# Which rows of the expert sum VectorE takes: one of two beside the first front's last stages, one of four in the attention's turns that hold a choice piece

## The chip, the cores and the metric

The kernel runs on one core of one Trainium2 chip. The metric is the device time of one execution in microseconds, as the median of the timed runs. Beside it stands one profiled execution, from which every row of the trace comes.

## The reference, cut to what matters

One decoder layer over 1024 tokens of width 1024: a mixer (latent attention with 8 heads beside a short convolution), a cross-attention with 256 memory tokens, and an expert layer (PEER), each added to the stream `h`. The change touches the way in which the expert layer's last sum is shared out:

```python
def peer_ffn(hn, w_pq, sub_keys, u_experts, v_experts):
    ...                       # product keys choose 8 x 16 experts of 16384 for each token
    def block(args):
        xb, eb, gb = args
        u_sel = jnp.take(u_experts, eb, axis=0)
        a = jax.nn.gelu(jnp.einsum('td,thkd->thk', xb, u_sel)) * gb
        v_sel = jnp.take(v_experts, eb, axis=0)
        return jnp.einsum('thk,thkd->td', a, v_sel)
```

For each token and each of its 128 experts a row of u is multiplied with the token, and a row of v, times a weight, is added to the token's output.

## The kernel before

The tokens lie in 8 blocks of 128. A block's experts are worked through as 128 "rows", in 64 pairs: row n is one gather by GpSimd (line 755) of 128 experts, one for each token, each with its u and its v row side by side (1 MB in all), into one of 8 slots `rows`. There are 1024 rows and 512 pairs. Row n then passes:

1. VectorE multiplies its u half with `hn` and sums (`product`, line 1731), into `dots`.
2. ScalarE makes the gelu (line 795) and the weight (line 799).
3. The weighted v half is added to the block's output by one of two engines. If `OWNED[n]`, ScalarE makes a diagonal matrix of the weights (line 806) and TensorE multiplies it with the v half, two products that the trace shows as four records (line 1130), into two PSUM banks that are VectorE's to read at the block's end (line 1716). If not, VectorE adds it to `acc_v` in one instruction (`add_row`, line 1742).
4. The gather of row n + 8 into the same slot waits for the engine that summed row n.

Beside the rows run four "fronts", g = 0 to 3, of two blocks each: everything of the layer that comes ahead of the experts. A front is written out by hand as a list of stages (`STAGES`), and each engine's program has the stages in the same order. Between its steps an engine takes "units" of row work from a generator (`take(work, n)`), so many for a stage as `ROOMS` says. In its unit p VectorE makes the products of rows 2p and 2p + 1 and then adds row 2p - 1 if that is its own; TensorE, in its unit p, sums those of rows 2p - 2 and 2p - 1 that are its own; ScalarE makes the weights and diagonals of 2p and 2p + 1. So the odd row of pair p - 1 is added in unit p. Each engine works in order.

Front 0 runs alone up to about 290 us; from there its last stages are run with units 0 to 12 between them. Front 1 starts in unit 13. After front 3 (unit 371) only row work is left. The stage `head` is the attention: 20 turns, 0 to 19, of one unit each, units 51 to 70 in front 1, 165 to 184 in front 2 and 292 to 311 in front 3. In turn i TensorE makes the scores of head-block i (line 1329, 1331, the mask 1333), turns the probabilities of i - 3 (line 1345), takes its unit of row work, and weighs the values of i - 4 (line 1358). VectorE takes the maximum (line 1913), ScalarE the exponent (line 905) and the copy `probT` (line 916). Turns 16 to 19 have no new scores.

The choice of the experts (top-k and its index arithmetic) is VectorE's, cut into pieces of some microseconds (`piece`), one in a unit, for such units as `row_work` names.

VectorE has the rows with n modulo 4 = 3 always. In a "halved" pair it has the odd row in any case, so one row of two. Before, the halved pairs are those whose odd row falls into the stages `HALVED` of fronts 1 to 3, of which `head` is one:

```python
HALVED = ("head", "wo", "pT", "cb", "nT", "pq", "ps")
...
OWNED = [n % ROWS_A_TURN < OWN and not (n // 2 in HALVED_PAIRS and n % 2) for n in range(ROWS)]
```

(`ROWS_A_TURN` is 4 and `OWN` is 3.) `OWN_BEFORE` and `ADDED_BEFORE` count both kinds and give the waits their numbers. The weights' chunks come through a ring of 4 buffers `wbuf`, loaded by SyncE, each when the products with the chunk four before it are done.

Of the kernel before, what the change touches and what calls it, by code (L numbers as in the profile page):

```python
# [18 lines left out]
BLOCKS = SEQ // P  # L19
# [25 lines left out]
HB = 2  # L45
# [15 lines left out]
BLOCK_PAIRS = EXPERTS // 2  # L61
# [6 lines left out]
LEAD = 16  # L68
# [10 lines left out]
FIRST_UNITS = 13  # L79
# [9 lines left out]
HALVED = ("head", "wo", "pT", "cb", "nT", "pq", "ps")  # L89


def halved_pairs():
    pairs, unit = set(), FIRST_UNITS
    for g in range(1, NG):
        for stage, jobs in STAGES:
            n = jobs * ROOMS[g][stage]
            if stage in HALVED:
                pairs.update(range(unit - 1, unit + n - 1))
            unit += n
    return pairs  # L100


HALVED_PAIRS = halved_pairs()
ROWS = SEQ * EXPERTS // P

# [2037 lines left out]
```

How the kernel before makes its waits and increments, by code:

```python
        def filled(eng, part, stage, i):  # L509
            eng.wait_ge(bank_set, JOB[part, stage, i] + 1)
# [1 line left out]
        def emptied(eng, part, stage, i):  # L513
            n = JOB[part, stage, i]
            eng.wait_ge(act_out if EMPTIER[n] == "A" else dve_out, COUNT[n])
# [14 lines left out]
        def chunk_in(eng, no):  # L531
            eng.wait_ge(w_in[no % WRING], CHUNK_IN[no])
# [46 lines left out]
            def released(no):  # L579
                last = CHUNK_LAST[no - WRING]
                if not isinstance(last, tuple):
                    sp.wait_ge(bank_set, last + 1)
                elif last[0] == "late":
                    sp.wait_ge(late_set, last[1] + 1)
                elif last[0] == "score":
                    sp.wait_ge(score_set, last[1] + 1)
                else:
                    sp.wait_ge(weigh_set, last[1] + 1)
# [6 lines left out]
            def load_head(g, hd):  # L596
                n = g * HB
                if hd < HRING:
                    released(chunk_no(g, C_HEAD + hd // 2))
                else:
                    sp.wait_ge(score_set, g * HH + HB * (hd - HRING + 1))
                sp.dma_start(head_keys(g, hd)[:, 0:n * P], keys_d[hd, :, 0:n * P]).then_inc(key_in[hd % HRING], 16)
                if hd < HRING:
                    released(chunk_no(g, C_HEAD + 2))
                else:
                    sp.wait_ge(weigh_set, g * HH + HB * (hd - HRING + 1))
                sp.dma_start(head_vals(g, hd)[:, 0:n * VDIM], vals_d[hd, :, 0:n, :].rearrange("p b d -> p (b d)"))\
```

## Time and profile before

| | before |
|---|---|
| median of 3 timed runs | 3232.66 us (3222.03 to 3233.22) |
| the profiled execution, its own time | 3230.31 us |
| its span, first to last instruction | 3228.5 us |
| mean granted clock of TensorE | 0.917 |
| TensorE busy with products | 2592.5 us (80%) |
| VectorE busy | 2284.8 us (71%) |
| ScalarE busy | 1360.1 us (42%) |
| GpSimd busy | 1206.9 us (37%) |
| moved by DMA | 1242 MB, mean 385 GB/s |
| rows summed by VectorE, by TensorE | 341, 683 |
| share of the chain of waits | DMA 38%, TensorE 30%, VectorE 15% |

Busy shares are means over stages with different limits. The chain of waits is the work that ended last, followed back from the end; what stands on it in a stage is what a change there has to shorten or will lengthen. Of TensorE's time a part goes at a granted clock of 0.5, which is its level of 1.2 GHz; 1.0 is 2.4 GHz.

### The profile page before, as it was taken

What the parts mean: (1) busy time and instruction counts of PE and PEld (TensorE: products, weight loads), DVE (VectorE), ACT (ScalarE), POOL (GpSimd) and SP (SyncE); (2) the same over time, 40 slices, a digit from 0 to 9 for tenths busy, and PEclk for the clock granted to TensorE, in tenths of its full rate; (3) what the DMA queues carried; (4) which work ended last, traced back from release to release, by engine and by line L of the source; (5) the groups of instructions that cost most, each with busy time, mean ns of one, the idle gap of its engine ahead of it and who ended that gap; (6) DMA issues with size and microseconds to landing.
All of it is one profiled execution on the core that took longest, in us unless ns stands there. A gap on an engine that the chain in (4) does not pass through costs nothing.

```text
span 3228.5 us, 29822 instructions
## 1 busy us (share of the span) xinstructions
PE 2592.5 (80%) x8412; PEld 1463.7 (45%) x8412; DVE 2284.8 (71%) x4811; ACT 1360.1 (42%) x3649; POOL 1206.9 (37%) x1051
## 2 busy tenths in 40 slices
PE   8998899778887888877887888887988666666666
PEld 7666566344544554544544454553545222222222
DVE  1324778777668676887768767888677877687765
ACT  1222534673533434853533434773443433333333
POOL 0001343433433434343434434334344444444443
PEclk9999999889989999898999999888999898989888
DMA  5455999999999999999999999999999999999998
GB/s 223 162 202 206 350 412 419 412 412 390 416 390 419 391 416 408 401 393 394 420 418 421 403 420 401 391 385 396 404 417 420 421 416 421 421 413 410 421 421 335
DMA packets 189237, 1242.22 MB, mean 385 GB/s; under 512 B 22032, under 2 KB 31248, under 8 KB 44176
## 3 DMA queue, kind: packets, MB, share of 16 engines
q0 software_dynamic: 147456, 1073.81, 81.5%
q1 hardware_dynamic: 40464, 162.32, 12.9%
q10 hardware_dynamic: 1152, 4.19, 0.3%
q8 instruction: 67, 1.10, 0.1%
q14 instruction: 98, 0.80, 0.1%
HBM read 1225.82 MB, written 18.61 MB: 385 GB/s over the span
## 4 chain that ended last, share of the span: by engine, by line
DMA 38%; PE 30%; DVE 15%; ACT 6%; issue 5%; POOL 3%; DVEq 2%; ACTq 1%; SPq 0%; POOLq 0%
DMA rows<-in_experts,idx 38%; PE ps L1130 11%; PE ps L1166 8%; DVE rows L1731 4%; DVE acc_v L1742 4%; POOL rows L755 3%; PE ps L1152 2%; ACT L905 1%; PE ps L1189 1%; PE ps L1203 1%; PE ps L1358 1%; PE ps L1113 1%; ACT probs L905 1%; PE ps L1411 1%; PE ps L1329 1%
## 5 line engine op out<-in xcount | busy, mean ns | idle before, releaser
L755 POOL DMA_INDIRECT rows<-in_experts,idx x1024 | 1203.1, 1175 | 1996.2 <-PE ps L1130 965.7
L1130 PE MATMUL ps<-rows,diag 128*128 128x512 f32 x2732 | 1439.3, 664 | 466.1 <-ACT diag L806 439.9
L1731 DVE CUSTOM_DVE_ANT_0 rows<-rows,hn 128x1024 f32<-128x1024 f32 x1024 | 1235.7, 1223 | 606.8 <-DMA rows<-in_experts,idx 586.3
L1130 PEld LDWEIGHTS ps<-rows,diag 128*128 128x128 f32 x2732 | 544.1, 210 | 1173.1 <-ACT diag L806 653.8
L795 ACT ACTIVATE gelu<-dots 128x1 f32<-128x1 f32 x1024 | 206.7, 202 | 1381.5 <-DVE dots L1731 1364.3
L1166 PE MATMUL ps<-T,wbuf 128*128 128x256 f32 x1920 | 459.1, 392 | 34.4 <-DVE T L1800 12.5
L1166 PEld LDWEIGHTS ps<-T,wbuf 128*128 128x128 f32 x1920 | 376.4, 197 | 146.4 <-issue 59.8
L1742 DVE SCALAR_TENSOR_TENSOR acc_v<-rows,weight,acc_v 128x1024 f32<-128x1024 f32 x341 | 436.9, 1281 | 0.6 <-ACT weight L799 0.6
L799 ACT ACTIVATE weight<-gelu,gate 128x1 f32<-128x1 f32 x1024 | 301.7, 295 | 74.0 <-issue 2.4
L806 ACT ACTIVATE diag<-ident,weight 128x128 f32<-128x128 f32 x683 | 274.3, 402 | 59.4 <-PE ps L1130 2.7
L1152 PE MATMUL ps<-wbuf,T 128*128 128x512 f32 x416 | 192.3, 604 | 9.2 <-issue 6.8
L795 ACT ACT_TABLE_LOAD x104 | 133.4, 1283 | 1.8
L1152 PEld LDWEIGHTS ps<-wbuf,T 128*128 128x128 f32 x416 | 80.4, 195 | 111.2 <-issue 107.3
L1329 PE MATMUL ps<-wbuf,qT 96*128 96x256 f32 (+1 forms) x128 | 58.4, 562 | 41.6 <-ACT probs L905 41.5
L1913 DVE TENSOR_REDUCE nmx<-ps 128x1 f32<-128x128 f32 (+3 forms) x64 | 48.2, 754 | 53.4 <-PE ps L1333 53.4
L1731 DVE DVE_READ_ACCUMULATOR2_ANT dots<- 128x1 f32 x1024 | 83.5, 82 | 0.0
L1358 PEld LDWEIGHTS ps<-wbuf,probT 128*128 128x128 f32 x384 | 51.3, 195 | 28.2 <-issue 27.3
L905 ACT ACT_TABLE_LOAD x48 | 61.6, 1283 | 0.9
L916 ACT COPY probT<-ps 128x512 f32<-128x512 f32 (+2 forms) x96 | 44.9, 468 | 37.6 <-PE ps L1345 37.3
L1345 PE MATMUL ps<-ident,probs 128*128 128x128 f32 x288 | 49.8, 284 | 12.7 <-ACT probT L916 12.7
L1329 PEld LDWEIGHTS ps<-wbuf,qT 96*128 96x128 f32 x128 | 23.2, 207 | 65.6 <-issue 43.8
L1358 PE MATMUL ps<-wbuf,probT 128*128 128x64 f32 x384 | 49.1, 272 | 2.9 <-ACT osq L924 2.9
(221 smaller groups left out, 1974.6 us busy)
## 6 DMA issues: line engine op xcount, KB each, us to landing
wbuf<-in_w_conv SPq DMA_DIRECT2D x24, 1024.0 KB, 10.2
wbuf<-in_w_o SPq DMA_DIRECT2D x16, 1024.0 KB, 10.7
wbuf<-in_w_pq SPq DMA_DIRECT2D x16, 1024.0 KB, 9.7
rows<-in_experts,idx POOLq DMA_INDIRECT x1024, 13.0
wbuf<-cross_a SPq DMA_DIRECT2D x12, 1024.0 KB, 12.1
wbuf<-cross_b SPq DMA_DIRECT2D x12, 1024.0 KB, 9.2
wbuf<-in_w_cq SPq DMA_DIRECT2D x8, 768.0 KB, 10.7
wbuf<-in_w_ckvr SPq DMA_DIRECT2D x8, 576.0 KB, 13.1
```

Of the source, the lines that this page charges most:

```text
L755: pool.indirect_dma_start(out=rows[n % RR][:], out_offset=None, in_=w["experts"][:, :], in_offset=bass.IndirectOffsetOnAxis(ap=idx[:, b % ...
L795: act.activation(gelu[:, p % 4, r:r + 1], dots[:, p % 4, r:r + 1], ACT.Gelu_apprx_tanh)
L799: act.activation(weight[:, p % 4, r:r + 1], gelu[:, p % 4, r:r + 1], ACT.Copy, scale=gate[:, b % 2, k:k + 1]).then_inc(av_set, 1)
L806: act.activation(diag[:, m % DIAGS, :], ident[:], ACT.Copy, scale=weight[:, p % 4, r:r + 1]).then_inc(diag_set, 1)
L905: act.activation(probs[:, i % 3, 0:n], head_scores(i, n), ACT.Exp, bias=nmx[:, i % 4:i % 4 + 1], accum_out=rsum[:, i % HB, i // HB:i // HB ...
L1130: mm = pe.matmul(ps[:, 6 + half, :], diag[:, m % DIAGS, :], rows[n % RR][:, D + half * HALFC:D + (half + 1) * HALFC], start=(k == 0), stop ...
L1152: mm = pe.matmul(dst, src[:, 4 * q + k, tokens(b)], first_xo(c + q - C_XO, k) if early(g, c) else chunk(chunk_no(g, c + q))[:, k * HALFC:( ...
L1166: mm = pe.matmul(dst[:, m * GT:(m + 1) * GT], chunk(chunk_no(g, c + q))[:, k * width + col:k * width + col + P], T[:, 4 * q + k, :], start ...
L1329: pe.matmul(dst[:, c:c + m], qT[:, hd, tokens(b)], head_keys(g, hd)[:, c:c + m], start=True, stop=True, skip_group_check=True)
L1358: mm = pe.matmul(ps[:, 5, i % 8 * VDIM:(i % 8 + 1) * VDIM], probT[:, i % 2, k * P:(k + 1) * P], v, start=(k == 0), stop=(k == blocks - 1))
L1731: dve.tensor_tensor_reduce(out=rows[n % RR][:, 0:D], in0=rows[n % RR][:, 0:D], in1=hn[:, b % 3, :], scale=1.0, scalar=0.0, op0=ALU.mult, o ...
L1742: dve.scalar_tensor_tensor(out=acc_v[:, b % 2, :], in0=rows[n % RR][:, D:2 * D], scalar=weight[:, n // 2 % 4, n % 2:n % 2 + 1], in1=acc_v[ ...
```

## The change

Two things change in the set of halved pairs. The pairs 0 to 11, whose odd rows are added in units 1 to 12, that is beside front 0's last stages, are now halved. And in the attention a pair is no longer halved if the unit in which its odd row would be added holds a piece of the choice, which the new function `has_choice` decides.

```diff
+def has_choice(unit):
+
+    b, at_pair = divmod(unit, BLOCK_PAIRS)
+    late = range(48, 62) if (b + 1) % HB else range(BLOCK_PAIRS - LEAD, BLOCK_PAIRS)
+    return b + 1 < BLOCKS and b and at_pair in late or b and at_pair < 28 and at_pair % 2
+
+
 def halved_pairs():
-    pairs, unit = set(), FIRST_UNITS
+    pairs, unit = set(range(FIRST_UNITS - 1)), FIRST_UNITS
     for g in range(1, NG):
         for stage, jobs in STAGES:
             n = jobs * ROOMS[g][stage]
             if stage in HALVED:
-                pairs.update(range(unit - 1, unit + n - 1))
+                pairs.update(u - 1 for u in range(unit, unit + n) if stage != "head" or not has_choice(u))
             unit += n
     return pairs
```

All else follows from `OWNED`: which engine sums a row, whether a diagonal is made for it, and what its slot's next gather waits for.

## Rows read from the trace of the kernel before

**Rows 1.** The page's slices of the span: DMA and the rate.

```profile
DMA  5455999999999999999999999999999999999998
GB/s 223 162 202 206 350 412 419 412 412 390 416 390 419 391 416 408 401 393 394 420 418 421 403 420 401 391 385 396 404 417 420 421 416 421 421 413 410 421 421 335
```

**Rows 2.** The page's costliest groups: the three engines' shares in summing rows.

```profile
L1130 PE MATMUL ps<-rows,diag 128*128 128x512 f32 x2732 | 1439.3, 664 | 466.1 <-ACT diag L806 439.9
...
L1742 DVE SCALAR_TENSOR_TENSOR acc_v<-rows,weight,acc_v 128x1024 f32<-128x1024 f32 x341 | 436.9, 1281 | 0.6 <-ACT weight L799 0.6
...
L806 ACT ACTIVATE diag<-ident,weight 128x128 f32<-128x128 f32 x683 | 274.3, 402 | 59.4 <-PE ps L1130 2.7
```

**Rows 3.** Windows: width, busy time of each engine (instructions), clock, DMA share, GB/s.

```profile
2100.00:2165.00 65.00, 59.50 (x309) 42.14 (x307) 52.12 (x144) 51.02 (x102) 23.34 (x20) 0.92 0.98 376
...
345.00:355.00 10.00, 10.00 (x57) 8.09 (x56) 8.95 (x22) 4.87 (x11) 2.93 (x2) 0.86 0.43 154
365.00:380.00 15.00, 15.00 (x54) 9.82 (x53) 13.14 (x23) 6.80 (x24) 7.13 (x6) 1.00 0.89 327
```

**Rows 4.** Chain of waits beside front 0's last stages: start us, us, what.

```profile
326.13 1.20 DVE acc_v L1742
...
331.61 0.61 DVE h L1827
...
355.72 6.40 DMA wbuf<-in_w_pq
...
364.15 3.43 PE ps L1130 x8
...
371.04 1.72 PE ps L1130 x4
```

**Rows 5.** VectorE in order of time, there: start, us, ..., [idle before it].

```profile
317.58 0.69 DVE L1827 TENSOR_TENSOR h<-h,ps 128x512 f32<-128x512 f32 x1 [6.82 <-PE ps L1152]
...
363.78 0.17 DVE L1792 RECIPROCAL rinv<-std 128x2 f32<-128x2 f32 x1 [9.14 <-ACT std L763]
```

**Rows 6.** TensorE in order of time, second front's attention.

```profile
692.93 1.22 PE L1329 MATMUL ps<-wbuf,qT 96*128 96x256 f32 x2 [4.35 <-ACT probs L905]
```

**Rows 7.** Chain of waits, second front's attention: a row at the half clock.

```profile
696.07 3.43 PE ps L1130 x4
```

**Rows 8.** A window in the third front's attention.

```profile
1370.00:1375.00 5.00, 4.49 (x27) 3.30 (x26) 4.89 (x11) 4.79 (x10) 2.81 (x2) 1.00 1.02 423
```

**Rows 9.** TensorE in order of time, third front's attention, turns 13 and 15.

```profile
1367.08 1.12 PE L1329 MATMUL ps<-wbuf,qT 96*128 96x512 f32 x2 [1.16 <-ACT probs L905]
...
1378.58 1.12 PE L1329 MATMUL ps<-wbuf,qT 96*128 96x512 f32 x2 [0.67 <-ACT probs L905]
```

**Rows 10.** Chain of waits, fourth front's attention: its pieces of row work.

```profile
2124.30 2.72 PE ps L1130 x4
...
2138.11 1.72 PE ps L1130 x4
...
2149.47 2.68 PE ps L1130 x4
...
2159.88 1.72 PE ps L1130 x4
```

**Rows 11.** ScalarE in order of time, fourth front's attention, turn 16.

```profile
2144.38 0.40 ACT L806 ACTIVATE diag<-ident,weight 128x128 f32<-128x128 f32 x1
...
2144.94 0.29 ACT L799 ACTIVATE weight<-gelu,gate 128x1 f32<-128x1 f32 x1
2145.14 0.56 ACT L916 COPY probT<-ps 128x512 f32<-128x512 f32 x1
```

**Rows 12.** All gathers: count, duration min, median and max in ns.

```profile
L755 POOL DMA_INDIRECT rows<-in_experts,idx x1024: 932/938/2002, 288.4 to 3203.3; - x171
```

**Rows 13.** GpSimd in order of time, fourth front's attention: one gather.

```profile
2103.36 1.79 POOL L755 DMA_INDIRECT rows<-in_experts,idx  x1 [3.85 <-PE ps L1130]
```

**Rows 14.** VectorE at the same time.

```profile
2103.12 1.22 DVE L1731 CUSTOM_DVE_ANT_0 rows<-rows,hn 128x1024 f32<-128x1024 f32 x1
```

## Prediction

> **What bounds the kernel now.** I read the page's slices first. From the fifth slice to the last but one the DMA engines are at 9 tenths or more, and over the same slices GB/s lies between 385 and 421 [rows 1]. The reader is to see that from about 400 us on the kernel is limited by the gathers, and that the only places where an engine's microsecond can count are those where DMA is not full or moves fewer bytes. The page's groups then give the two prices of a row: VectorE adds one in 1281 ns, and TensorE takes 4 records of 664 ns mean for it, with 402 ns of ScalarE for the diagonal [rows 2]. The windows show where DMA has room: 0.43 busy from 345 to 355 us, 0.89 from 365 to 380, and 0.98 at only 376 GB/s in the last attention [rows 3]. Last I read the chain of waits and the engines' own order of time in the first front's end and in the three attentions that the change touches [rows 4 to 10].
>
> **What the change moves.** `HALVED_PAIRS` decides, for the odd row of a pair whose number is 1 modulo 4, who sums it; rows of number 3 modulo 4 are VectorE's in any case. Counting the sets: pairs 0 to 11 come in, so rows 1, 5, 9, 13, 17 and 21 go from TensorE to VectorE. Out go rows 129, 133, 137 (second front's attention), 353, 357, 361, 365 (third) and 609, 613, 617, 621 (fourth): 11 rows go from VectorE to TensorE. VectorE's sum falls from 341 rows to 336. No gather, load or product is added; each moved row changes only which semaphore its slot's next gather waits for.
>
> **First front, rows 1 to 21.** Off TensorE come 6 rows of 1.72 us at the full clock [rows 4], 10.3 us; on VectorE come 6 x 1.28 = 7.7 us. Row by row:
> Row 1 stands on the chain ahead of the first block's last projection, so that projection ends 1.72 us sooner. VectorE waits 6.82 us for it [rows 5], which hides row 1's add.
> Rows 5 and 9 are added between the two additions to `h` at 317.58 and 331.61. There the chain is VectorE's own (its adds count 1.20 us each on it) [rows 4, 5], so this stretch becomes 2.40 us longer, and the 3.44 us taken off TensorE beside it are worth nothing. Balance at 332 us: -1.72 + 2.40 = +0.7.
> Row 13 leaves TensorE ahead of the release of the chunk that lands at 362.12 (355.72 + 6.40): -1.72. Rows 17 and 21 leave the two pieces marked x8 at 364.15 and 376.21, of which the first is shown: -3.44 [rows 4]. Their adds are hidden: VectorE idles 9.14 us before 363.78 [rows 5], and row 21's falls where VectorE waits for gathers. ScalarE drops six diagonals of 0.40 us, off the chain. Balance on TensorE at 387 us: +0.7 - 1.7 - 3.4 = -4.4.
> How much of that lasts is for DMA to say. The gap of 345 to 355 opens because gather 20 waits for row 12, which isn't made earlier (0.7 later, if anything). What can be filled is 11% of 365 to 380, 1.7 us [rows 3], and the chunk's load that starts 1 us sooner. I take -2.5, with 0 and -4.4 as ends.
>
> **Second front's attention, rows 129, 133, 137.** TensorE has 4.35 us of waiting for ScalarE right after the first of them [rows 6], and two waits of similar kind behind the others. I take 0, with 0 and +1.
>
> **Third front's attention, rows 353 to 365.** All of VectorE (4.89 of 5 us), ScalarE (4.79) and DMA (1.02, 423 GB/s) are full there [rows 8]. Each moved row gives TensorE 1.72 us. After the first it has a wait of 1.16 us, after the second one of 0.67 [rows 9], so 0.6 + 1.1 us show on TensorE; the third and the fourth meet waits as long as themselves. ScalarE gets a diagonal more, 0.4 to 0.5. Most of these 2.6 us lies under DMA at its full rate. I take +1, with 0 and +3.
>
> **Fourth front's attention, rows 609 to 621.** Here the chain is TensorE's and ScalarE's in turns, and the four pieces of row work that stand on it (2124.30, 2138.11, 2149.47, 2159.88) are exactly turns 13, 15, 17 and 19 [rows 10], in which the four rows arrive. Each gets a second row: 4 x 1.72 = 6.9 us. The diagonals of the first three lie in ScalarE's busy stretches: the shown order (a diagonal at 2144.38, the next weight at 2144.94 and the copy at 2145.14, 0.20 after it) becomes weight, diagonal, copy with 0.38 + 0.31 in place of 0.20, 0.5 us each, 1.5 in all [rows 11]. VectorE's 4 x 1.28 us less are worth nothing, since no piece of the chain between 2104 and 2164 is an add. DMA can't hide it: at 376 GB/s against some 420 in the last slices it is starved in this stretch by the gathers that wait for TensorE, and behind it DMA is full, so nothing is caught up. I take 6.9 + 1.5 = +8.4. The low end is 0, if DMA hides all; the high end 4 x 3.43 + 1.5 = 15.2, a row at the half clock costing 3.43 [rows 7].
>
> TensorE's clock matters for this price. Two of the four pieces took 2.72 and 2.68 us in place of 1.72 [rows 10], which is the 1.2 GHz level for part of them, after stretches where the engine waited for ScalarE. More row work fills such waits; what that could give back is a rival below.
>
> **Sum.** Against the profiled execution (span 3228.5 us, own time 3230.3, 1.8 outside the span): -2.5 + 0 + 1 + 8.4 = +6.9, 3237.2. The median of the timed runs is 2.4 above the profiled one, but one of the three was 8.3 below it, so I don't shift the sum: 3237.
>
> **Rivals.**
> *Attention is hidden under DMA.* If the rate of 376 GB/s in the fourth attention is what DMA can do with that mix of packets, TensorE's extra work only uses waits of the gathers. For it: DMA's busy share of 0.98 [rows 3]. Against: the four pieces on the chain [rows 10]. Time: 3230.3 - 2.5 = 3228, 3226 with the whole -4.4.
> *VectorE's relief pays.* In all attentions 11 x 1.28 = 14 us leave VectorE; for it VectorE's 4.89 of 5 in the third [rows 8]. If it were the bound in all three, the time would be 3230.3 - 2.5 - 14 = 3214. Against: the chain of rows 10 has none of it.
> *TensorE's clock stays up.* The second row of a turn fills part of the waits for ScalarE ahead of which the clock fell. The two slow pieces alone would give back 2.72 + 2.68 - 2 x 1.72 = 2.0 us [rows 10], and with as much again for the scores and weighings around them 4: 3233. Against: one more row in every second turn shortens no wait by much. The Trainium skill (TensorE: Matmul & The Clock Gate, "What's actually happening") says that the throttled clock is the default state and that activity releases it, which is this rival's ground. The trace agrees that the half clock follows waits; that so little more work is enough, no row of it shows.
> *TensorE falls to the half clock in the turns with the extra row* (the one that ends slower). Place: the third and fourth attentions. Price: 3.43 a row [rows 7], 4 x 3.43 + 1.5 = 15.2 in the fourth, and 13.7 less waits of some 6 in the third, 8: +23 - 2.5, 3251. It decides for slower by over 0.5% once a moved row costs over (16 + 2.5) / 8 = 2.3 us on the chain. For it: two of the four pieces are slow already. Against: added work doesn't lengthen the idle time ahead of them.
> *VectorE's adds hold up the gathers in the first front.* A gather is 0.94 us in the median and 2.00 at most; the one at 2103.36 took 1.79, and it began 0.24 us after a product of two tiles had begun on VectorE [rows 12 to 14]. An add reads two tiles as well. Six adds then cost up to 6 x 0.85 = 5.1 us on GpSimd, and if half of it lies on the way of a late gather the first front's gain is gone: 3230.3 + 9.4 = 3240. Against: GpSimd waits there for rows longer than this. The Trainium skill (SBUF — State Buffer, "Who interferes with whom") states that a VectorE instruction with two SBUF inputs contends with a GpSimd one that reads SBUF. The trace agrees with the price.
>
> **Chances.** Forecast 0.47; hidden under DMA 0.22; clock stays up 0.10; VectorE's relief 0.05; half clock 0.05; gathers held up 0.11. What a measurement can tell from no change is about 0.5%, 16 us; faster than that needs nearly all of VectorE's relief, 0.03; slower needs the half clock, 0.05; the rest, 0.92, is no change that can be told. The range: forecast, the hidden, the clock and the held-up cases hold 0.90; from 3226 (hidden, whole gain) less the spread of single runs, to 3240 plus half of the way to the fourth attention's high end. I take 3224 to 3246.
>
> **What the profile after would show.** The diagonals become 688 from 683, and the adds 336 from 341. In the first front TensorE's last piece of row work before the second front's turned input ends some 4 us sooner, and DMA from 365 to 380 is above 0.89; if it is not, the first term is wrong. In the fourth attention, turns 13, 15, 17 and 19 have x8 where they had x4, and the time from the first choice piece to the last weighing grows by about 8 us; if it grows by under 3, the hidden rival holds; if these pieces are 5 us and more, the half clock does. Gathers in the first front of 1.7 us and more, more of them than before, with TensorE no earlier at 387, would show them held up. The prediction would be wrong if the rows' order let later stages give back what the attention costs, or if the attention's ScalarE waits swallow the second row.

## The result, and the profile after

| | before | after |
|---|---|---|
| median of the timed runs beside each other | 3229.88 us (3222.03 to 3233.22, 6) | 3242.64 us (3240.95 to 3250.01, 6) |
| ratio after / before, 95% interval | | 1.0048 [1.0037, 1.0058] |
| span of the profiled execution | 3228.5 us | 3239.1 us |

The change costs 12.8 us between the medians, and 15.5 by the ratio (0.0048 x 3230), which compares runs that lie side by side. The interval of the ratio doesn't hold 1, so the change is clear of noise, but its middle lies within the 0.5% that the prediction counts as no change that can be told. The forecast was 3237 us in a range of 3224 to 3246; the time after is in it, 5.6 us above the forecast. The forecast's own +6.9 us, though, a ratio of 1.0021, lies below the measured interval: the change costs more than was said.

The page's groups of the kernel after (every line number is 7 higher than before) show that what the prediction announced was done: 688 diagonals and 336 adds where [rows 2] had 683 and 341.

```profile
L1137 PE MATMUL ps<-rows,diag 128*128 128x512 f32 x2752 | 1451.4, 665 | 460.5 <-ACT diag L813 433.2
...
L1749 DVE SCALAR_TENSOR_TENSOR acc_v<-rows,weight,acc_v 128x1024 f32<-128x1024 f32 x336 | 430.3, 1281 | 2.9 <-ACT weight L806 2.9
...
L813 ACT ACTIVATE diag<-ident,weight 128x128 f32<-128x128 f32 x688 | 276.3, 402 | 61.3 <-PE ps L1137 4.4
```

Where the time comes in is read from the starts of the same gather in both kernels, since the gathers are the one thing that both have 1024 of in the same order. Counted from 0, gather n starts later after than before by:

| gather | 7 | 20 | 24 | 36 | 100 | 250 | 376 | 450 | 550 | 612 | 632 | 1023 |
|---|---|---|---|---|---|---|---|---|---|---|---|---|
| later by, us | 1.0 | 1.1 | 4.9 | 1.5 | 2.4 | 1.3 | 4.0 | 1.2 | 4.1 | 4.8 | 11.1 | 10.6 |

Steps that are given back (at 24, 376) stand beside two that stay. One is from gather 612 to 632, in the fourth front's attention, +6.3 us; from there to the end only 0.5 us is caught up. The other, +2.9 us from gather 450 to 550, lies where no row was moved: over the other kernels tried, this stretch is 0.3 us shorter to 4.0 longer than in this profile of before, so it need not be the change's. The 10.6 us by which the two profiles differ at gather 1023 are therefore no measure of the change. The two gathers in GpSimd's order of time, after:

```profile
2114.97 1.76 POOL L762 DMA_INDIRECT rows<-in_experts,idx  x1 [3.75 <-PE ps L1137]
...
2185.27 0.96 POOL L762 DMA_INDIRECT rows<-in_experts,idx  x1 [1.64 <-PE ps L1137]
```

and the same two before:

```profile
2110.14 1.76 POOL L755 DMA_INDIRECT rows<-in_experts,idx  x1 [3.75 <-PE ps L1130]
...
2174.17 0.96 POOL L755 DMA_INDIRECT rows<-in_experts,idx  x1 [1.64 <-PE ps L1130]
```

The chain of waits of the kernel after, in that stage, answers to [rows 10]. It shows turns 13, 15, 17 and 19, and between the second and the third of them what ScalarE does in turn 16:

```profile
2127.24 3.44 PE ps L1137 x8
...
2142.25 3.44 PE ps L1137 x8
...
2149.85 0.29 ACT weight L806
...
2150.79 0.30 ACT weight L806
...
2151.21 0.27 issue
2151.47 0.57 ACT probT L923
...
2156.26 5.98 PE ps L1137 x8
...
2169.27 3.44 PE ps L1137 x8
...
2175.59 0.69 DVE oss L1932
```

The reader is to see x8 four times where there was x4: 16.30 us on the chain for 8.84. In the third of them part of the time went at the half clock (5.98 us for 3.44). From the first weight's start to the copy `probT` it is 1.62 us; before it was 1.14 (2144.00 to 2145.14), so the extra diagonal costs ScalarE 0.5 us a turn.

In the first front the chain answers to [rows 4] like this:

```profile
349.73 1.72 PE ps L1137 x4
...
355.05 9.83 DMA wbuf<-in_w_pq
...
364.92 3.78 PE ps L1173 x8
368.70 2.06 PE ps L1137 x4
...
374.22 1.72 PE ps L1137 x4
...
379.39 1.72 PE ps L1137 x4
...
384.56 1.72 PE ps L1137 x4
```

Two pieces that were x8 are x4, as predicted. But the chunk takes 9.83 us and not 6.40, and the eight products behind it 3.78 and not 1.99. The windows of the kernel after, beside [rows 3]:

```profile
345.00:355.00 10.00, 10.00 (x63) 9.04 (x63) 9.39 (x24) 5.58 (x13) 2.98 (x2) 0.81 0.34 111
...
365.00:380.00 15.00, 15.00 (x50) 10.90 (x51) 11.55 (x20) 4.87 (x17) 4.92 (x4) 0.86 0.82 316
```

DMA's share from 365 to 380 us was to rise above 0.89 and fell to 0.82. By the prediction's own sign, its first term is wrong. (`wbuf<-in_w_pq` is the load of a chunk of the weights `w_pq`; the products of line 1173 are the first to use it.)

### The profile page after: what moved, and what is told of

Same layout as the page of the kernel before. It is cut to its first block, busy times and chain, and to the rows that moved or that the text cites. A ratio compares the mean times of both kernels' runs of the same rounds, so it can differ in the third digit from the quotient of the medians.

```text
span 3239.1 us, 29862 instructions
## 1 busy us (share of the span) xinstructions
PE 2604.6 (80%) x8432; PEld 1467.5 (45%) x8432; DVE 2278.9 (70%) x4806; ACT 1362.4 (42%) x3654; POOL 1204.7 (37%) x1051
## 3 DMA queue, kind: packets, MB, share of 16 engines
q1 hardware_dynamic: 40464, 162.32, 12.8%
## 4 chain that ended last, share of the span: by engine, by line
DMA 37%; PE 30%; DVE 15%; ACT 6%; issue 5%; POOL 3%; DVEq 2%; ACTq 1%; SPq 0%; POOLq 0%
DMA rows<-in_experts,idx 36%; PE ps L1137 11%; PE ps L1173 8%; DVE rows L1738 4%; DVE acc_v L1749 4%; POOL rows L762 3%; PE ps L1159 2%; ACT L912 1%; PE ps L1196 1%; PE ps L1210 1%; ACT probs L912 1%; PE ps L1365 1%; ACT L802 1%; ACTq L805 1%; ACT probT L923 1%
## 5 line engine op out<-in xcount | busy, mean ns | idle before, releaser
L762 POOL DMA_INDIRECT rows<-in_experts,idx x1024 | 1200.9, 1173 | 2008.9 <-PE ps L1137 982.7
L1749 DVE SCALAR_TENSOR_TENSOR acc_v<-rows,weight,acc_v 128x1024 f32<-128x1024 f32 x336 | 430.3, 1281 | 2.9 <-ACT weight L806 2.9
L923 ACT COPY probT<-ps 128x512 f32<-128x512 f32 (+2 forms) x96 | 45.0, 469 | 44.7 <-PE ps L1352 44.4
## 6 DMA issues: line engine op xcount, KB each, us to landing
wbuf<-in_w_o SPq DMA_DIRECT2D x16, 1024.0 KB, 10.6
wbuf<-in_w_ckvr SPq DMA_DIRECT2D x8, 576.0 KB, 13.3
```

The lines of the kernel that those rows point to most:

```text
L762: pool.indirect_dma_start(out=rows[n % RR][:], out_offset=None, in_=w["experts"][:, :], in_offset=bass.IndirectOffsetOnAxis(ap=idx[:, b % ...
L1749: dve.scalar_tensor_tensor(out=acc_v[:, b % 2, :], in0=rows[n % RR][:, D:2 * D], scalar=weight[:, n // 2 % 4, n % 2:n % 2 + 1], in1=acc_v[ ...
```

## The experiments

The theory is the prediction's: the fourth front's attention costs 8.4 us, the third's about 1, and the first front gives 2.5 back. Each time below is the median of 5 to 12 runs; each ratio is against 17 to 30 runs of the kernel before on the same chip, whose medians were 3227.1 to 3229.4. Differences in us are the ratio's, times 3229, unless they are said to be from a trace. Each kernel has one trace only, of one execution, so a difference between two traces holds what executions differ by as well.

### The parts of the change, one by one

The first front alone:

```diff
-                pairs.update(u - 1 for u in range(unit, unit + n) if stage != "head" or not has_choice(u))
+                pairs.update(range(unit - 1, unit + n - 1))
```

> Only the pairs 0 to 11 are halved (rows 1, 5, 9, 13, 17, 21 to VectorE); the attention is as before. By the prediction's first term -2.5 us against before. By the theory formed from the trace after (gathers 20 and 21 leave 1.1 and 1.6 us later, so the chunk of w_pq that the products at 365 us wait for lands 9.8 us after its issue in place of 6.4, and eats what TensorE gave up): 0 to +2 us, gather 24 some 4 to 5 us late and gather 32 some 1 us late. If the whole slowdown lay in the first front: +13.

Measured: 3231.09 us, ratio 0.9999 [0.9989, 1.0010], which is between -3.6 and +3.2 us. No gain is seen; the -2.5 us of the forecast lies within that interval, so the time alone doesn't exclude it.

The attention alone:

```diff
-    pairs, unit = set(range(FIRST_UNITS - 1)), FIRST_UNITS
+    pairs, unit = set(), FIRST_UNITS
```

> Only the attention's change (11 rows back to TensorE); pairs 0 to 11 as before. By the prediction +9.4 us (fourth front +8.4, third +1). If attention is hidden under DMA: 0. If the parts add up with the measured +12.8 and a first front of 0 to +2: +11.

Measured: 3242.29 us, 1.0038 [1.0026, 1.0050], +12.3 us. The change's cost lies here, within what the intervals can tell.

Of it, the fourth front's four rows alone (the first line as in the kernel before it, the condition `stage != "head" or g < 3 or not has_choice(u)`):

> Only rows 609, 613, 617, 621 go back to TensorE. By the prediction +8.4 us, with four doubled pieces of row work on the chain. Hidden rival: under +3. Half-clock rival: over +13.

Measured: 3236.29 us, 1.0022 [1.0011, 1.0034], +7.1 us (3.6 to 11).

And the second's and the third's alone (with `g == 3` in place of `g < 3`):

> Only rows 129, 133, 137, 353, 357, 361, 365 go back to TensorE. By the prediction +1 us (0 to +4). If each of these rows costs as much as one of the fourth front: 7 x 2.1 = +15. If VectorE's relief pays: below -2.

Measured: 3230.62 us, 1.0006 [0.9993, 1.0018], +1.9 us (-2.3 to +5.8). In its trace the stretch between gathers 340 and 450 takes 327.59 us, before 327.55: no cost of the third attention is left at its end.

### What makes the fourth attention's price

ScalarE's share alone: rows 609, 613, 617 and 621 stay VectorE's, and ScalarE makes a diagonal for them that nobody reads, into a tile that is dead by then.

```diff
+                            elif n in (609, 613, 617, 621):
+                                act.drain()
+                                act.activation(cos_t[:].rearrange("p b f -> p (b f)"), ident[:], ACT.Copy,
+                                               scale=weight[:, p % 4, r:r + 1])
```

> The kernel before, but ScalarE makes a diagonal (same input, same shape) for rows 609, 613, 617 and 621 that nobody reads; VectorE still adds these rows and TensorE has no more work. By the prediction ScalarE's share of the fourth attention's price is +1.5 us. If ScalarE is what the doubled turns are limited by: +5 and more. If it is off the chain: 0. The trace should show it better than the time: from gather 612 to gather 632.

Measured: 3227.68 us, 0.9995 [0.9984, 1.0006]; in its trace 1.4 us more between gathers 612 and 632 (65.47 us for 64.03). The time can't show so little: its interval is -5.2 to +1.9 us.

TensorE's share alone: rows 608, 612, 616 and 620 are multiplied a second time, with the diagonal that is there, so each counts twice in the output.

```diff
+                        if n in (608, 612, 616, 620):
+                            for half in range(2):
+                                mm = pe.matmul(ps[:, 6 + half, :], diag[:, m % DIAGS, :],
+                                               rows[n % RR][:, D + half * HALFC:D + (half + 1) * HALFC],
+                                               start=False, stop=False)
```

> The kernel before, but TensorE multiplies rows 608, 612, 616 and 620 (those before the four moved ones) twice with the diagonal that is there, so these four rows count twice in the output. ScalarE's and VectorE's work is unchanged. If TensorE's time on the chain is the cause, +6.9 us, and nearly the whole of what the four moved rows cost (measured +7, 3.6 to 11). If ScalarE's diagonal or the change of who frees the slot is the cause: under +2.

Measured: 3234.97 us, 1.0015 [1.0006, 1.0024], +4.8 us, and +6.6 us between gathers 612 and 632. Here VectorE keeps all its rows and ScalarE its diagonals, so nothing but TensorE's four extra records in each of four turns makes that.

Ten rows in place of four: no pair of the fourth attention is halved (`if stage != "head" or g < 3`), so every odd turn gets a second row.

> No pair is halved in the fourth front's attention: ten rows go back to TensorE (turns 1, 3, ... 19) in place of four. If the price is one of the chain, it holds in turns without a choice piece too: 10 x 2.1 = +21 us. If the price belongs to the turns with a piece: +8 as with four rows. If DMA hides what TensorE does in the earlier turns: between.

Measured: 3247.23 us, 1.0050 [1.0034, 1.0066], +16 us; between gathers 596 and 632 the trace shows 131.90 us, before 114.36: +17.5, which is 1.75 for each of the ten. The even pace of the stage shows more. From gather 600 to 604, to 608, to 612, two turns each with one moved row, this kernel takes 15.01, 15.00 and 15.01 us, and before takes 12.81, 12.80 and 12.81. The chain of `e8_fourth_all` has, from a first weight to the copy `probT` and then the second row:

```profile
2080.39 0.29 ACT weight L806
...
2082.01 0.57 ACT probT L923
...
2087.79 3.43 PE ps L1137 x8
```

The second row makes the piece of TensorE 3.43 us for 1.72, and from the weight to the copy it is 1.62 us for 1.14 (2088.42 to 2089.56 before). So 1.7 + 0.5 = 2.2 us at the full clock: the whole price of a row, with both of its parts, as the prediction had it, and in turns of which none holds a choice piece. The first rows, up to gather 596, show none of it.

These gather intervals have a spread of their own, though, that a single pair of profiles hides. The windows between gathers 612 and 632, one kernel after the other; columns are the width, busy time of TensorE, its weight loads, VectorE, ScalarE and GpSimd (instructions), clock, DMA share, GB/s. Before:

```profile
2110.14:2174.17 64.03, 53.98 (x263) 37.09 (x262) 54.01 (x159) 45.47 (x92) 22.49 (x21) 0.87 0.98 385
```

`e12_last_two` (below), whose fourth attention is that of before:

```profile
2111.99:2170.96 58.97, 49.17 (x263) 34.11 (x262) 53.88 (x159) 45.36 (x92) 24.90 (x20) 0.96 1.01 412
```

After:

```profile
2114.97:2185.27 70.30, 58.91 (x279) 38.53 (x278) 49.23 (x155) 46.97 (x96) 22.37 (x20) 0.90 0.92 361
```

`e3_fourth`:

```profile
2113.82:2186.03 72.21, 60.84 (x279) 39.92 (x278) 49.26 (x155) 47.09 (x96) 22.84 (x21) 0.90 0.91 350
```

`e9_tensor_only`:

```profile
2109.20:2179.81 70.61, 60.57 (x279) 39.44 (x278) 53.90 (x159) 45.46 (x92) 22.77 (x20) 0.90 0.92 350
```

The reader is to see two things. First, the same work took 64.03 us in the execution of before at a clock of 0.87, and 58.97 in that of `e12_last_two` at 0.96, with DMA at 412 GB/s: 376 or 385 GB/s is no limit of that mix of packets. Second, the profiles fall into two groups, by whether the first front's rows are those of before:

| profiles | gathers 612 to 632, us |
|---|---|
| first front as before, four rows not moved | 64.03, 64.29 (before, `e4_second_third`) |
| first front as before, four rows moved | 71.72, 72.21 (`e2_attention`, `e3_fourth`) |
| first front changed, four rows not moved | 60.52, 62.19, 60.34, 58.97 (`e1_front`, `e6_front_late`, `e7_front_early`, `e12_last_two`) |
| first front changed, four rows moved | 70.30 (after) |

Like with like, the four rows cost 7.8 us with the old front and 9.8 with a changed one (where the four rows have one profile only). The 6.3 us between after and before compare two different groups. What parts the groups is TensorE's clock in turn 13, whose scores took 2.88 to 2.93 us in seven profiles with the old first front (before and the six from `e2_attention` to `e8_fourth_all` shown so far) and 1.56 in all five with a changed one. Why a change so much earlier should matter there is not known. `e13_both_engines` (below), whose first front is the old one, has 1.56 too and takes 60.46 us, and `e10_even_fourth` has 1.92 and takes 62.22, so a changed front is not needed for it.

### Why the first front gives nothing

The early three rows (pairs 0, 2 and 4: rows 1, 5, 9), and the late three (pairs 6, 8 and 10: rows 13, 17, 21):

```diff
-    pairs, unit = set(range(FIRST_UNITS - 1)), FIRST_UNITS
+    pairs, unit = set((0, 2, 4)), FIRST_UNITS
```

The second kernel has `set((6, 8, 10))` there; the attention is as before in both.

> Only rows 1, 5 and 9 go to VectorE. By the prediction's own working +0.7 us at the second block's last projection; by the chunk theory the chunk then lands late as in the whole change (9 to 10 us after its issue in place of 6 to 7) and gather 36 against gather 7 comes out at +3 to +5 us. If the late chunk is chance: gather 36 at +0.7.

> Of the first front's rows only 13, 17 and 21 go to VectorE. By the theory that rows 5 and 9 make VectorE's chain longer and so send gathers 20 and 21 off 1.1 to 1.6 us late, into the way of the chunk of w_pq, these are gone here: gather 20 leaves as before, the chunk is issued 1.7 us sooner, and TensorE is 3.5 to 5 us ahead at the end of the front; gather 36 against gather 7: -2 to -4 us, time -1 to -4. If the chunk's time of 6.4 us grows by what it is issued sooner (it has to wait for gathers 20 and 21 anyway): chunk lands where it did, -2.

Measured: early 3234.12 us, 1.0018 [1.0008, 1.0027], +5.8 us; late 3230.67 us, 1.0004 [0.9991, 1.0018]. The early kernel's gather 36 comes 3.4 us later against gather 7, as its chunk theory has it, but its chunk took 7.62 us and not 9 to 10. The late three alone should have shown the gain, and don't. So the next one leaves row 13 out as well (`set((8, 10))`, rows 17 and 21):

> Only rows 17 and 21 go to VectorE, both behind the chunk's release. The chunk lands as before (6 to 7 us), TensorE gives up 3.4 us behind it: gather 36 against gather 7 at -1.7 (what DMA has idle from 365 to 380) to -3.4, time -1 to -3. If DMA, not TensorE, sets the pace there: 0.

Measured: 3228.45 us, 1.0006 [0.9997, 1.0015], -1 to +4.8 us: no gain in the time here either. In the traces the two kernels part at the chunk. The chain of `e6_front_late`:

```profile
353.26 9.52 DMA wbuf<-in_w_pq
...
362.83 3.78 PE ps L1173 x8
366.61 2.35 PE ps L1137 x4
```

and of `e12_last_two`:

```profile
358.27 6.72 DMA wbuf<-in_w_pq
...
365.05 1.99 PE ps L1173 x8
367.04 1.72 PE ps L1137 x4
```

GpSimd's gathers 20 and 21 ahead of the chunk, of `e6_front_late`:

```profile
349.93 1.69 POOL L762 DMA_INDIRECT rows<-in_experts,idx  x1 [7.91 <-PE ps L1137]
351.93 1.05 POOL L762 DMA_INDIRECT rows<-in_experts,idx  x1 [0.30 <-issue]
```

and of `e12_last_two`:

```profile
353.23 1.05 POOL L762 DMA_INDIRECT rows<-in_experts,idx  x1 [8.20 <-PE ps L1137]
354.95 1.94 POOL L762 DMA_INDIRECT rows<-in_experts,idx  x1 [0.66 <-PE ps L1137]
```

With row 13 moved the chunk is issued 1.3 us behind the start of gather 21 (353.26 - 351.93), without it 3.3 (358.27 - 354.95). Counted from the start of gather 20 it is 3.3 us (353.26 - 349.93) and 5.0 (358.27 - 353.23): 1.7 us sooner, one row of TensorE. All fourteen profiles side by side; seven others have the first front of before and a normal chunk (`e2_attention`, `e3_fourth`, `e4_second_third`, `e5_scalar_only`, `e8_fourth_all`, `e9_tensor_only`, `e13_both_engines`):

| kernel | row 13 moved | chunk issued behind gather 21 | chunk's us | landed behind the start of gather 20 | TensorE's wait for it | the next x8 products |
|---|---|---|---|---|---|---|
| before | no | 3.3 us | 6.40 | 11.5 | 1.74 | 1.99 |
| seven others, front of before | no | 3.3 | 5.72 to 7.01 | 10.8 to 12.1 | 1.06 to 2.35 | 1.99 to 2.00 |
| `e12_last_two` | no | 3.3 | 6.72 | 11.8 | 2.07 | 1.99 |
| `e7_front_early` | no | 3.3 | 7.62 | 12.7 | 2.96 | 2.59 |
| `e10_even_fourth`, front of before | no | 3.2 | 8.28 | 13.3 | 3.62 | 3.78 |
| `e6_front_late` | yes | 1.3 | 9.52 | 12.9 | 4.86 | 3.78 |
| `e1_front` | yes | 1.1 | 10.18 | 13.5 | 5.52 | 3.78 |
| after | yes | 1.1 | 9.83 | 13.2 | 5.17 | 3.78 |

So row 13 does release the chunk 1.7 us sooner against gather 20, but the chunk doesn't land sooner: it lands 12.9 to 13.5 us behind the start of that gather, and before 11.5. About half of its longer time is only that it was issued sooner. `e10_even_fourth` (below) warns against calling this row 13's doing alone. Up to here it is the kernel before, row for row, and its execution shows the late chunk and the slow products as well:

```profile
352.97 8.28 DMA wbuf<-in_w_pq
...
361.29 3.78 PE ps L1167 x8
365.07 4.71 PE ps L1131 x8
```

With row 13 moved it is three profiles of three, without it one of eleven. TensorE waits 5.17 us for it after, and 1.74 before:

```profile
364.92 3.78 PE L1173 MATMUL ps<-T,wbuf 128*128 128x256 f32 x8 [5.17 <-DMA wbuf<-in_w_pq]
```

It comes back at the half clock: 3.78 us for products that take 1.99. What that makes of the stretch is read from gather 20 to gather 36. It takes 45.06 us before and 44.4 to 45.7 in the seven others, but 50.0 in `e10_even_fourth`; 45.5, 45.6 and 45.9 in after, `e1_front` and `e6_front_late`; 48.0 in `e7_front_early`; and 41.95 in `e12_last_two`, a gain of 3.1 us, some 2 of which still stand at gather 100. (Against gather 7 that gain is hidden: up to gather 13 the execution of `e12_last_two` ran at a clock of 0.84 where before had 0.95, and took 2.8 us longer, as did those of `e4_second_third` and `e5_scalar_only`.) Yet the gain doesn't show in the time of `e12_last_two`.

### A version that was to be faster

If a TensorE row on the chain costs 1.7 us, then one taken off should give as much. Before, TensorE sums the even row in turns 1, 3, ..., 11 of the fourth attention; here VectorE has those six as well.

```diff
+EVEN_ADDED = {2 * (first + i - 1) for first, turns in ((292, range(1, 12, 2)),) for i in turns}
-OWNED = [n % ROWS_A_TURN < OWN and not (n // 2 in HALVED_PAIRS and n % 2) for n in range(ROWS)]
+OWNED = [n % ROWS_A_TURN < OWN and not (n // 2 in HALVED_PAIRS and n % 2) and n not in EVEN_ADDED for n in range(ROWS)]
...
-                    if 1 <= p <= PAIRS and not OWNED[2 * p - 1]:
-                        add_row(2 * p - 1)
+                    if 1 <= p <= PAIRS:
+                        for n in (2 * p - 2, 2 * p - 1):
+                            if not OWNED[n]:
+                                add_row(n)
```

> The change turned round: the kernel before, but in turns 1, 3, 5, 7, 9 and 11 of the fourth front's attention VectorE adds the even row as well, so TensorE has no row work in them. 6 x (1.72 + 0.5) = 13 us leave the chain of TensorE and ScalarE. VectorE's two turns of 12.8 us go from 9.6 to 10.9 busy. If the chain is what limits this stage: -8 to -13 us. If DMA at 376 GB/s is at its limit there: -3 to 0.

Measured: 3235.61 us, 1.0018 [1.0007, 1.0028], 5.8 us slower. Its windows:

```profile
2060.00:2080.00 20.00, 16.92 (x76) 12.63 (x77) 14.76 (x20) 15.21 (x29) 6.80 (x6) 0.77 0.86 332
2080.00:2100.00 20.00, 18.11 (x95) 13.47 (x94) 15.68 (x20) 15.90 (x27) 6.60 (x6) 0.89 0.87 317
```

The same windows before:

```profile
2060.00:2080.00 20.00, 18.71 (x104) 13.54 (x105) 16.12 (x21) 18.93 (x36) 9.05 (x7) 1.00 0.98 372
2080.00:2100.00 20.00, 19.54 (x107) 14.17 (x108) 14.29 (x19) 18.45 (x35) 7.58 (x7) 1.00 1.02 378
```

The clock fell from 1.00 to 0.77 and 0.89. But VectorE also has a second add in these turns, which could delay its maxima and with them ScalarE. The last kernel parts the two: VectorE adds the six rows, and TensorE multiplies them all the same, with ScalarE's diagonals, so that they count twice in the output; the slot's next gather waits for both. Against the kernel before:

```diff
+BOTH = {2 * (292 + i - 1) for i in range(1, 12, 2)}
+ADDED = [not own or n in BOTH for n, own in enumerate(OWNED)]
...
-                elif OWNED[m]:
-                    pool.wait_ge(mm_set, OWN_BEFORE[m + 1])
                 else:
-                    pool.wait_ge(ax_set, ADDED_BEFORE[m + 1])
+                    if OWNED[m]:
+                        pool.wait_ge(mm_set, OWN_BEFORE[m + 1])
+                    if ADDED[m]:
+                        pool.wait_ge(ax_set, ADDED_BEFORE[m + 1])
...
-                    if 1 <= p <= PAIRS and not OWNED[2 * p - 1]:
-                        add_row(2 * p - 1)
+                    if 1 <= p <= PAIRS:
+                        for n in (2 * p - 2, 2 * p - 1):
+                            if ADDED[n]:
+                                add_row(n)
```

> The even rows of turns 1, 3, ... 11 of the fourth front's attention are added by VectorE, as where the change was turned round, but TensorE multiplies them too (they count twice in the output), so TensorE's and ScalarE's work is that of the kernel before and VectorE's that of the turned-round kernel. If TensorE's half clock, which came with its lighter turns, made that one slower: no change of the time (-3 to +3), a granted clock of 0.95 and more from 2060 to 2100, two turns in 12.8 us. If VectorE's second add made it slower: +4 to +8 and two turns in 14 us, with a clock near 1.0.

Measured: 3231.5 us, 1.0008 [0.9997, 1.0018]. Its windows:

```profile
2060.00:2080.00 20.00, 19.70 (x109) 14.20 (x108) 18.40 (x23) 18.92 (x35) 7.53 (x7) 1.00 1.01 383
2080.00:2100.00 20.00, 19.54 (x114) 14.46 (x113) 15.95 (x20) 18.32 (x36) 8.44 (x6) 1.00 0.98 367
```

From gather 600 to 604, to 608, to 612, two turns each, it takes 12.81 us three times, as before (12.81, 12.80, 12.81); `e10_even_fourth` takes 13.42, 14.78 and 15.82. VectorE's second add is hidden; what made the turns longer is that TensorE, and ScalarE with it, had less to do. The chains say how. Two turns of `e10_even_fourth`, the scores and the row that stand on it:

```profile
2076.77 2.09 PE ps L1330 x4
...
2080.57 2.00 PE ps L1131 x4
```

and of `e13_both_engines`:

```profile
2078.24 1.56 PE ps L1332 x4
...
2080.89 1.72 PE ps L1133 x4
```

Of two turns the chain spends 6.4 us in ScalarE's part in one kernel (2070.34 to 2076.77) and 6.3 in the other (2071.90 to 2078.24), and in TensorE's part 7.8 (2076.77 to 2084.53) and 6.4 (2078.24 to 2084.68). Nearly all of the difference is TensorE's, at its lower clock. There is a second reason why nothing was to be won. In `e13_both_engines`, as before, the chain goes through TensorE's work in the odd turns. With the rows of the odd turns gone it goes through the even turns, and those have a row of their own, the x4 at 2080.57. An estimate of two turns at the full clock is ScalarE's 6.4 us and the 6.1 that an even turn of TensorE took before (2073.54 to 2079.62): 12.5 us for 12.81. So even without the clock about 0.3 us was to be had in two turns, and not 2.2. No kernel tried here beats before.

## Why the prediction came out right, point by point

**Fourth attention, +8.4 us: right.** Its two parts were 6.9 for TensorE and 1.5 for ScalarE. Shown alone they are 6.6 (`e9_tensor_only`) and 1.4 (`e5_scalar_only`), in one trace each, against the profiled execution of before; turns 5 to 11 of `e8_fourth_all` show the same two parts as 1.7 and 0.5 us a row. Together they are 7.1 us (3.6 to 11) by the time of `e3_fourth`, and in the traces 7.8 with the old first front and 9.8 with a changed one. The prediction speaks of four pieces of row work on this chain; there is a fifth, of 1.72 us at 2156.21, in turn 18, which no moved row touches. What the prediction had not seen is that this stage took 64 us in some profiles and 59 to 62 in others, and that its own was of the slow ones. The slow piece is there with the second row too: of the four pieces after, that of turn 17 took 5.98 us, between 3.44 at the full clock and 6.9 at half.

**DMA can't hide it: right.** Its share between gathers 612 and 632 fell to 0.92 from 0.98, and of the 11.1 us at gather 632 only 0.5 was caught up to gather 1023 (1.8 of 10.2 in `e2_attention`). `e12_last_two` shows 412 GB/s there, so what was 376 to 385 was starved, as argued. The prediction's first paragraph misreads [rows 1], though: over the slices that it names the rate is 350 to 423 GB/s, not 385 to 421, and the 350 is the fifth slice, 323 to 404 us, in which the first front's gap lies. Nothing in its sum uses these bounds.

**Second and third attention, 0 and +1: right within what can be told.** The time of `e4_second_third` says +1.9 with an interval of -2.3 to +5.8. After is 2.3 us longer from gather 340 to 376 and `e2_attention` 2.8, but `e4_second_third` only 0.6, and up to gather 450 after is 0.5 shorter than before. That a price appears and is then taken in by DMA fits this, and isn't shown.

**First front, -2.5: wrong.** The step that failed is "Row 13 leaves TensorE ahead of the release of the chunk that lands at 362.12 (355.72 + 6.40): -1.72". The release came 1.7 us sooner, but the 6.40 us was taken as fixed. The chunk took 9.83 and landed 1.7 us later against gather 20 than before, with a half-clock restart of TensorE behind it (3.78 for 1.99). Added up from gather 20 to 36, that is +1.7 for the landing, +1.8 for the restart, -1.4 for row 17 (2.06 for 3.43) and -1.7 for row 21: +0.4, and after is 0.4 longer there. Rows 17 and 21 alone gave nearly what was said: 3.1 us in the trace of `e12_last_two` for a predicted 3.44, though not in its time. Why the chunk lands late is open: row 13 moved goes with it three times of three, but `e10_even_fourth` has it once without.

Rows 1, 5 and 9 were put at +0.7 by the balance -1.72 + 2.40. The trace of `e7_front_early` has +0.5 from gather 7 to 20, in line with that. Its further 2.9 us up to gather 36 are the chunk (7.62 for 6.40: 1.2), the products behind it (2.59 for 1.99: 0.6) and the two rows behind those (4.53 for 3.43: 1.1). `e10_even_fourth` loses 5.0 us in the same place without any of these rows moved, so this need not be their price. The 5.8 us of its time are not in its trace, which ends only 1.8 us later than that of before; where they arise, and why `e1_front` shows 0 although its early part alone costs 5.8, is open. The intervals of the ratios are 3 to 4 us wide to each side.

**The rivals.** Hidden under DMA (3228) and VectorE's relief (3214): excluded by the interval, which reaches from 12.0 to 18.7 us above before. So is the half clock in all four turns (3251, pieces of 6.9 us), if narrowly, and by the number alone so are 3233, 3240 and the forecast's own 3237; one piece of four is near it. The clock that stays up (3233): turn 13's piece of 2.72 us, which was slow before, went at full clock after (3.44 for two rows), but turn 17's did not. The extra row is not what kept the clock up there: with it the scores of turn 13 took 2.93 us in `e2_attention` and `e3_fourth`, and without it 1.56 in `e1_front` and `e12_last_two`. The gathers held up by adds (3240): a gather does take longer beside such work. In the trace of before, 487 gathers start while a product or an add of VectorE runs and take 1.39 us in the mean, the other 537 take 0.98. But it isn't what the first front lost. Gather 20 took 1.94 us for 1.02, and gather 21 1.05 for 1.91, so the two together took 2.99 for 2.93. And `e1_front`, which has all six adds, shows no cost in its time.

**The sum.** Predicted +6.9, measured +12.8 by medians and +15.5 by the ratio. The first front's missing gain is 2.5 of the difference; second and third perhaps 0.9 (1.9 - 1). That makes 10.3 and leaves 2.5 by the medians, or 5.2 by the ratio, unexplained. 10.3 is below the ratio's interval (12.0 to 18.7), so something is missing; the fourth attention's 9.8 in place of 8.4 would give 1.4 of it. `e3_fourth` and `e4_second_third` add to 9.0 where both together measure 12.3, which is within the intervals, and stays unsettled. That the time fell into the range, 22 us wide, says little: a first front of +0.4 in place of -2.5 couldn't have left it.

## What to carry to other kernels

A piece of work added on the chain of waits, in a stage whose DMA is starved, cost its whole duration here, and the chain names such pieces one by one; a busy share would have hidden them. A piece taken off is not worth as much: the next chain may lie just behind it, and TensorE may lose its clock. A microsecond won ahead of a transfer's release counts only if the transfer also lands sooner: check what else is on the DMA queues at the new issue time. And before taking a profile of one execution as the base for a stage, look at whether its slow pieces are the clock's, since the same work took 8% less in another profile.

## What was not expected of the hardware

**Less work on TensorE made its stage slower through the clock.** With six rows fewer in eleven turns (`e10_even_fourth`) the granted clock went from 1.00 to 0.77 and 0.89 in the two windows, and the scores on the chain at 2076.77 took 2.09 us for four products that took 1.56 in `e13_both_engines`. The wait for ScalarE ahead of them was 1.89 us, and 0.26 in `e13_both_engines` (at 2078.24). Put the multiplications and their diagonals back and the clock is 1.00 and the pace 12.81 us again. The Trainium skill (TensorE: Matmul & The Clock Gate, "What's actually happening") has the throttled clock as the default and activity as what releases it; these two runs agree with that. Two turns took 0.6 to 3.0 us more, where the work taken off had promised 2.2 less.

**A 1 MB load took 5.7 to 8.3 us or 9.5 to 10.2**, by whether it was issued 3.2 to 3.3 or 1.1 to 1.3 us behind the start of a gather, in fourteen profiles. Part of that is the issue itself: it landed 10.8 to 13.3 us behind the start of the gather before that one when issued later, and 12.9 to 13.5 when issued sooner. That the distance is the cause was not isolated: row 13 moves it, and with it what the engines do beside.
